# A transformer layer on eight cores: twelve staging tiles for the first half's keys, and another order of the first loads

**Profiler page.** How to read it: one execution, slowest core, us unless ns; L and a number is a source line. 1 busy time by engine, 2 the same in 40 slices (tenths; PEclk the granted TensorE clock), 3 DMA queues, 4 the chain that set the end, 5 groups by cost and what they waited for, 6 DMA issues and landing times.

```text
span 1788.3 us, 32130 instructions; the slowest of 8 cores (1766.3 to 1788.3 us)
## 1 busy us (share of the span) xinstructions
PE 1625.2 (91%) x11936; PEld 1114.1 (62%) x11952; DVE 672.9 (38%) x1372; ACT 532.7 (30%) x1016; POOL 71.2 (4%) x141
## 2 busy tenths in 40 slices
PE   4499999994799999866999999999999999999994
PEld 1256564563588887745566666666666666666654
DVE  2103331214634054545510433455334553345157
ACT  2123321110156346555646122111221112211221
POOL 1000000200101000000000000000000000000000
PEclk9799999997999999988999999999999999999997
DMA  9935576996998643489638243342433424334245
GB/s 209 171 91 185 157 140 174 177 180 112 186 191 169 122 127 118 134 190 177 178 71 160 54 95 65 78 92 51 95 66 77 95 49 95 67 76 95 89 128 163
DMA packets 102103, 221.26 MB, mean 124 GB/s; under 512 B 10432, under 2 KB 72384, under 8 KB 97472
## 3 DMA queue, kind: packets, MB, share of 16 engines
q0 software_dynamic: 17920, 111.87, 35.0%
q1 hardware_dynamic: 84032, 107.33, 21.2%
HBM read 287.60 MB, written 43.44 MB: 185 GB/s over the span
## 4 chain that ended last, share of the span: by engine, by line
PE 80%; DMA 10%; DVE 5%; ACT 2%; issue 2%; SPq 2%; POOL 0%; DVEq 0%; ACTq 0%; POOLq 0%
PE bank L1025 25%; PE bank L1056 20%; PE bank L663 7%; PE bank L855 6%; PE bank L650 5%; PE bank L1070 4%; PE bank L740 3%; PE bank L635 2%; DMA wall<-w_in_l 2%; PE bank L723 2%; DMA x_scr<-Y 2%; PE bank L810 2%; DMA q_scr<-qst 2%; DMA x<-xp 1%; DVE hT L1513 1%
## 5 line engine op out<-in xcount | busy, mean ns | idle before, releaser
L1025 PE MATMUL bank<-mixed,w 128*128 128x384 bf16 (+1 forms) x3072 | 450.0, 308 | 0.0
L1025 PEld LDWEIGHTS bank<-mixed,w 128*128 128x128 bf16 x3072 | 299.2, 97 | 146.2
L1056 PE MATMUL bank<-hid,w 128*128 128x384 bf16 (+1 forms) x2496 | 364.7, 308 | 0.0
L1056 PEld LDWEIGHTS bank<-hid,w 128*128 128x128 bf16 x2496 | 243.1, 97 | 119.5
L1816 DVE TENSOR_TENSOR YA<-YA,bank 128x384 f32<-128x384 f32 (+1 forms) x288 | 138.6, 509 | 436.8 <-PE bank L1056 427.4
L1450 ACT ACTIVATE rl<-bank 128x384 f32<-128x384 f32 (+1 forms) x192 | 87.5, 456 | 574.0 <-PE bank L1025 574.0
L650 PE MATMUL bank<-hT,wall 128*128 128x384 bf16 (+2 forms) x832 | 134.5, 321 | 33.1 <-DMA wall<-w_in_l 17.6
L1816 DVE TENSOR_TENSOR YB<-YB,bank 128x384 f32<-128x384 f32 (+1 forms) x288 | 138.3, 509 | 28.5 <-PE bank L1056 19.5
L650 PEld LDWEIGHTS bank<-hT,wall 128*128 128x128 bf16 x832 | 82.8, 101 | 82.9 <-issue 50.1
L855 PE MATMUL bank<-mixed,wo 128*128 128x256 bf16 (+1 forms) x1024 | 118.6, 275 | 3.2 <-DVE mixed L1682 3.2
L663 PE MATMUL bank<-wall,hT 128*128 128x512 bf16 x544 | 118.7, 379 | 0.0
(11 more groups left out here) (153 smaller groups left out, 1242.3 us busy)
## 6 DMA issues: line engine op xcount, KB each, us to landing
w<-w_ff_l POOLq DMA_DIRECT2D x29, 2048.0 KB, 13.0
wall<-w_in_l POOLq DMA_DIRECT2D x32, 512.0 KB, 21.6
x_scr<-Y SPq DMA_DIRECT2D x24, 512.0 KB, 7.4
wo<-w_out_l POOLq DMA_DIRECT2D x16, 512.0 KB, 16.0
x<-xp SPq DMA_DIRECT2D x8, 768.0 KB, 11.9
x<-xm SPq DMA_DIRECT2D x8, 768.0 KB, 9.4
xr<-xm_r SPq DMA_DIRECT2D x12, 512.0 KB, 5.8
xr<-x_scr SPq DMA_DIRECT2D x12, 512.0 KB, 8.2
```

The costliest lines, as they stand in the source:

```text
L1025: m = pe.matmul(out=bk[:, 0:hi - lo], lhsT=w[:, ft, c, :], rhs=self.mixed[:, c, lo:hi], start=(c == 0), stop=(c == 15))
L1056: m = pe.matmul(out=bk[:, 0:hi - lo], lhsT=self.w2[k % 4][:, cc, dc * 128:(dc + 1) * 128], rhs=self.hid[j % 3][:, cc, lo:hi], start=(cc == ...
```

**Starting point.**

| | before |
|---|---|
| time, median of 3 | 1791.29 us |
| profiled execution, its own time | 1789.34 us |
| span of the slowest core (core 0) | 1788.3 us |
| spans of all cores | 1766.3 to 1788.3 us |
| PE busy | 1625.2 us (91%) |
| DVE, ACT busy | 672.9 us, 532.7 us |
| bytes moved, mean | 221.26 MB, 124 GB/s |
| chain that ended last | PE 80%, DMA 10%, DVE 5% |

**Task.**

```python
h = rmsnorm(x, g_mix_pre)
proj = jnp.einsum('ntd,de->nte', h, w_in)          # 2048 -> 4 x 1024
u = proj[..., :POOL_WIDTH]
q, k, v = [...]                                     # 8 heads x 128 each
q = rope(q, pos)
k = rope(k, pos)
...                                                 # pooling mixer and dilated attention
x = x + rmsnorm(jnp.einsum('nte,ed->ntd', mixed, w_out), g_mix_post)
x = x + rmsnorm(memory_attention(...), g_mem_post)
hf = jnp.square(jax.nn.relu(jnp.einsum('ntd,df->ntf', rmsnorm(x, g_ffn_pre), w_ff1)))
x = x + rmsnorm(jnp.einsum('ntf,fd->ntd', hf, w_ff2), g_ffn_post)
```

**Modification.** The six bf16 staging tiles for keys become twelve, in the same 9216 bytes; the f32 tiles for the second half's keys stay six, over the same bytes, so that an f32 tile waits until the two bf16 tiles under it have left. All eight key chunks are asked for in a row, without the wait for a piece of the second rows between the fourth and the fifth. The second rows (group 1) are asked for when key chunk 4 (the fifth) has landed instead of key chunk 1. The values' chunks still wait for the last piece of the second rows.

```diff
-        self.kstb = [sb("kstb%d" % i, [128, 384], BF16, o + 1536 * i) for i in range(6)]; o += 9216
+        self.kstb = [sb("kstb%d" % i, [128, 384], BF16, o + 768 * i) for i in range(12)]; o += 9216
...
-        self.d_ko = [dma("k_out%d" % i) for i in range(6)]
+        self.d_ko = [dma("k_out%d" % i) for i in range(12)]
...
         act.wait_ge(*self.mm("K", g, i))
-        if kk >= 6:
-            act.wait_ge(*self.d_ko[kk % 6](kk - 6))
+        self.k_room(act, g, kk)
...
-        return self.kstb[kk % 6] if GA[g][0] == "p" else self.kst[kk % 6]
+        return self.kstb[kk % 12] if GA[g][0] == "p" else self.kst[kk % 6]
+
+    def k_left(self, g, kk):
+
+        return self.d_ko[kk % 12 if GA[g][0] == "p" else kk % 6]
+
+    def k_room(self, eng, g, kk):
+
+        if GA[g][0] == "p":
+            if kk >= 12:
+                eng.wait_ge(*self.d_ko[kk % 12](kk - 12))
+        elif kk >= 30:
+            eng.wait_ge(*self.d_ko[kk % 6](kk - 6))
+        else:
+            for j in range(2):
+                eng.wait_ge(*self.d_ko[2 * (kk % 6) + j](12 + 2 * (kk % 6) + j))
...
         g.wait_ge(*self.d_x[2](0, 2))
-        for i in range(4):
-            self.load_chunk(i, self.w_in_l[16 + i], "k")
-        g.wait_ge(*self.d_x[5](1, 1))
-        for i in range(4, 8):
+        for i in range(8):
             self.load_chunk(i, self.w_in_l[16 + i], "k")
         g.wait_ge(*self.d_x[7](1, 3))
         for i in range(8):
...
-        sp.wait_ge(*self.d_w[1]("k"))
+        sp.wait_ge(*self.d_w[4]("k"))
         for q in range(4):
             self.sp_x(1, q)
...
-        for kk in range(18, 24):
-            sp.wait_ge(*self.d_ko[kk % 6](kk))
+        for kk in range(12, 24):
+            sp.wait_ge(*self.d_ko[kk % 12](kk))
```

More of the change, by code:

```diff
@@ L1548, in dve_proj @@
             k0 = self.k_key(g, 0)
-            if g:
-                dve.wait_ge(*self.d_ko[k0 % 6](k0 - 6))
-                dve.wait_ge(*self.d_ko[(k0 + 1) % 6](k0 - 5))
+            self.k_room(dve, g, k0)
+            self.k_room(dve, g, k0 + 1)
             self.dve_rotate(("k", g), self.cst[g % 2], [self.bk(("K", g, 0)), self.bk(("K", g, 1))], [("K", g, 0), ("K", g, 1)], self.rt,
@@ L1989, in sp_k @@
         d = {"p": self.kp_d, "m": self.o_k, "mem": self.o_mk}[src]
-        sp.dma_start(out=d[i * 128:(i + 1) * 128, lo:lo + n], in_=self.k_stage(g, kk)[:, 0:n]).then_inc(self.d_ko[kk % 6].up(kk), 16)
+        sp.dma_start(out=d[i * 128:(i + 1) * 128, lo:lo + n], in_=self.k_stage(g, kk)[:, 0:n]).then_inc(self.k_left(g, kk).up(kk), 16)
     def sp_v(self, g, half, t):
```

**After the run.** The kernel now needs 0.86% less time.

| | before | after |
|---|---|---|
| time, median | 1793.26 us (4 runs) | 1776.64 us (4 runs) |
| ratio, 95% interval | | 0.9914 (0.9886 to 0.9941) |
| profiled execution, its own time | 1789.34 us | 1775.55 us |
| span of the slowest core | 1788.3 us (core 0) | 1774.5 us (core 3) |
| start of the values (first value matmul), last core to reach them | 110.0 us (core 4) | 90.7 us (core 5) |

The kernel is faster by 0.9%.

What follows compares the result with a forecast made beforehand. The prediction took the filling of the first 90 us as the bound: last rows at 59 us plus 13 us gives 72 against 88.5 us, 16 us won, 14 us after slower cores and contention; forecast 1777 us, range 1769 to 1787.

Steps and rivals of the forecast that it cites:

- What bounds the kernel: First 90 us: TensorE idles 14 us before the fifth key chunk, asked for only when a piece of second rows has landed.
- The sharing of the eighth chunk with the values' chunks: Key loads before the change: the eighth key chunk takes 27 us, sharing its queue with the values' chunks.
- The landings: Loads after the change: fifth key chunk near 38 us, eighth near 51 us, last piece of second rows near 59 us.
- The sum: Loads after the fifth chunk: three chunks, rows, angles and key stores, about 5.7 MB at 270 GB/s, take 21 us.
- The path: Second group's start: last rows at 59 us plus 13 us gives the full matmul run at 72 us against 88.5 us.
- Everything behind is ordered by TensorE and moves along: Rest of the kernel after the filling: the time won early, put at 14 us, carries through to the end.
- The 2 us taken off for slower cores: Whole kernel: slower cores and contention may take some back, so 16 us of gain becomes 14 us.
- The values' chunks in time: Value loads: asked for some 15 us later, needed only after eight key units of about 21 us, so no stall.
- the twelve tiles remove waits that hardly show; they guard the faster evictions: Key staging tiles: waits removed hardly show, the tiles guard the faster key evictions; no size was given.
- The forecast way to a slower kernel: Queues filled by eight chunks: rows land near 78 us, second group 3 us later, value units stall 5 us: 1799 us; slower 0.05.

**Why the prediction was right, and which steps of it missed.**

The main cause: the first 90 us were bound by the order in which loads arrived, and the change puts the key chunks ahead of the second rows. TensorE's first value matmul moves from 104.1 to 89.5 us on the mean of the cores, and from 110.0 to 90.7 us on the last core to reach it. Of these 14.6 us, asking for the eight key chunks in a row brings 7.1 us alone (time 1787.4 us, ratio 0.9963). The rest needs both other parts together: with the rows moved behind the fifth chunk but only six tiles the values start at 97.1 us, with twelve tiles but the rows left behind the second chunk at 95.9 us, and with both at 89.5 us.

The time was forecast at 1777 us and measured at 1776.64 us. That the two meet so closely is in part luck, as several terms missed against each other.

- What bounds the kernel: forecast as the wait of the fifth chunk for the rows, a gap of 14 us on TensorE. Right: with the eight chunks in a row the gap is gone in every kernel that had them so, and the fifth chunk lands at 39.6 us on the mean even with the rows in their old place, against 51.1 us before. With only the values' chunks held back, and the fifth chunk still waiting for the rows, the gap stayed (13.19 us on one core) and the time did not move (ratio 0.9997).
- The sharing of the eighth chunk with the values' chunks, named beside it: a small part. Holding these back moved the eighth chunk's landing by 3.0 us and the start of the values by 2.7 us.
- The landings were forecast at 38 us (fifth chunk), 51 us (eighth) and 59 us (last rows). On core 0 they came at 34.5, 47.6 and 52.8 us, and on the mean of the cores at 36.0, 48.9 and 54.4 us. The sum took 5.7 MB at 270 GB/s, a rate placed between 151 GB/s for chunks alone and 308 GB/s "with rows and chunks". But that stretch of before, 33 to 39 us, held rows and no chunks (1.85 MB on SyncE's queue, 0.00 on GpSimd's). Rows and chunks together ran at 247 GB/s (core 0, 34.5 to 52.8 us), less than assumed. The rows were early all the same, because only 4.5 MB moved in that time: the angles and the stores, counted in the 5.7 MB, landed behind them, from 57.6 us on.
- The path: forecast as last rows plus 13 us, a full run of the second group's matmuls at 72 us. Measured: 68.1 us on core 0, but on no core did the squares wait for the last rows. They start behind the last key eviction, and from the first square to the full run it takes 17.2 us before (71.24 to 88.46) and after (50.94 to 68.13). So it is the eighth key chunk that sets the time, and this is why the place of the rows, which decides when it lands, counts.
- "Everything behind is ordered by TensorE and moves along": missed. In the two profiled executions the mean core is 14.6 us ahead at the start of the values, 12.2 us at the first pooling map, 10.4 us at the first matmul of the feed-forward part and 8.7 us at its end (1778.6 against 1769.9 us). Over the runs behind the ratios it ends at 1780.0 us before (27 runs) and 1770.3 us after (three runs), 9.7 us earlier.
- The 2 us taken off for slower cores: wrong in size and kind. Core 0 won 20.4 us up to the values where 16 were forecast, core 7, the earliest before, only 6.1 us. The metric takes the slowest core of each kernel, and gained more than the mean core did: over the same runs the slowest core ended 12.0 us behind the mean before and 5.4 us after. A larger gain up to the values, a loss behind them that the sum put at nothing, and cores that lie closer together came to about the 14 us of the forecast.
- The values' chunks in time: right. No gap stands ahead of the first value matmul.
- The step that missed most: "the twelve tiles remove waits that hardly show; they guard the faster evictions". That they remove nothing in the kernel before is right (twelve tiles alone: ratio 0.9992). But no price was put on the guard, and it is about half of the gain: without it the same order takes 1785.8 us. The forecast came out because its sum took the tiles' effect for granted. The number was at hand in the trace of before: the first two stores of the first group took 16.0 and 18.6 us to land on the mean of the cores, unseen under the 14 us gap and the slow chunks behind it. Once the keys come without a gap, ScalarE reaches the seventh at 47 us and the first store lands at 55 to 63 us; with six tiles it waited 9.3 to 17.0 us on the eight cores.
- Eight tiles would have done: 1778.8 us, intervals overlapping with those of twelve. So it is the eight keys of one group that need room, not more room everywhere.

The forecast way to a slower kernel, rows that land only at 78 us behind the chunks, did not come: they landed at 52.8 to 55.9 us. The Trainium skill, "DMA: Bandwidth & Descriptors", section "Queues, rings and completion order", says that each transfer engine goes round robin between the queues that have work for it, a packet at a time. The trace fits: with the rows asked for behind the second chunk, both queues advanced together, and on core 0 the four pieces of rows landed at 38.9, 44.0, 49.7 and 54.9 us and the fifth to the eighth chunk at 40.2, 45.3, 51.8 and 56.6 us.

What stays open: where the 5.9 us behind the start of the values go is known in part. From the end of the last query matmul to the first pooling map took 45.2 us before and 47.7 us after on the mean of the cores, and the store of the last query rows in it 28.8 and 31.4 us. Before, the cores reached the values over 13.3 us, after over 2.9 us, so that they now ask for the same things at the same time; that this is why was not tried. Nor was it tried to ask for the second group's angles behind the stores: with all of the change the first store landed 0.3 to 0.6 us behind these angles on every core, and 1.3 to 5.6 us behind the last rows.

**What to carry to other kernels.**

When TensorE waits for a chunk of weights, look at what was asked for ahead of it that nobody needs yet, and at a wait that holds the request itself. Before pricing such a change, list the waits that the gap hides: here a store of 96 KB behind 3 MB of rows and 384 KB of angles, 16 to 19 us long and free until the gap closed, then worth half of the gain. Here a staging ring of as many tiles as the group that must be evicted before the next step was enough. And compare the mean core as well as the slowest: a gain in one stage need not arrive at the end.

**What the runs showed of the hardware.**

- The bytes of a chunk count double where they are read. The kernel keeps the weights in f32 in device memory and as bf16 in SBUF, so a chunk of 512 KB as it lands is 1 MB as it is read, and the profile's GB/s count it as it lands. The page after bears this out, in its lines of queues (packets, MB, share of the 16 engines): twice the 111.87 MB of GpSimd's queue (q0) and the 107.33 MB of SyncE's (q1) less the 43.44 MB written make 287.6 MB, and 287.60 MB were read.

```profile
q0 software_dynamic: 17920, 111.87, 37.8%
q1 hardware_dynamic: 84032, 107.33, 21.7%
...
HBM read 287.60 MB, written 43.44 MB: 187 GB/s over the span
```

- So a busy share of 1 stands for 165 GB/s between 30 and 34 us of core 0 after, where only key chunks were in flight, and for 343 GB/s between 45 and 50 us, where it was nearly all rows (1.70 of 1.71 MB). Doubled, the chunks' 165 GB/s are some 330 GB/s read, an estimate from these rows; that chunks kept in bf16 would land twice as fast was not tried. The Trainium skill's "HBM Reference", section "Specifications (TRN2)", puts about 358 GB/s to a core when both of a pair load. Both stretches come near it, the rows as measured and the chunks by this estimate.

```profile
30.00:34.00 4.00, 4.00 (x25) 2.41 (x24) 1.80 (x4) 0.00 (x0) 0.00 (x0) 1.00 1.04 165
...
45.00:50.00 5.00, 3.42 (x22) 1.90 (x21) 0.00 (x0) 0.49 (x1) 0.00 (x0) 1.00 0.99 343
```

The two queues in the second of these stretches:

```profile
q1 hardware_dynamic: 309, 1.70, 96.3%
q0 software_dynamic: 7, 0.02, 2.5%
```

- A store of 96 KB landed in 1.6 us at best. The first store of the first group, with 3 MB of rows and 384 KB of angles ahead of it on the same queue, took 17.6 us on core 0 before, 20.2 us after, and 26.1 us with twelve tiles and the rows behind the second chunk.
- The gap cost more than its length: the fifth unit of before took 4.12 us at a granted clock that had fallen to 0.50 of full speed (1.2 GHz) in 45 to 55 us, against 2.76 us for the units behind it. After, the 15 us from 40 us on ran at 0.98.

```profile
45.00:55.00 10.00, 0.09 (x1) 0.12 (x2) 0.00 (x0) 0.00 (x0) 2.58 (x5) 0.50 0.95 145
```
